# FFN 1 of an encoder layer: at which finished product each weight split and each sum of weights is issued, and one sum made from another

### What is the reference?

```python
D_MODEL = 1024; SEQ = 1024; FFN_HIDDEN = 2816

def swiglu(x, w1, w2):
    z = x @ w1
    return (jax.nn.silu(z[..., :FFN_HIDDEN]) * z[..., FFN_HIDDEN:]) @ w2

def reference(x, ...):
    h = x
    h = h + MACARON * rms_norm(swiglu(rms_norm(h, ffn1_norm_pre[0]), ffn1_w1[0], ffn1_w2[0]), ffn1_norm_post[0])
    ...   # token mixer, FFN 2, per-layer embedding: the change touches none of them
    return h
```

### Which lines change?

Three things change. Weight splits on ScalarE get an additional wait for a named product (`SPLIT_AFTER`) or a named down step (`NEXT_AFTER`), sums on GpSimd likewise (`SUM_AFTER`), and the orders of ScalarE and VectorE are rewritten so that no weight split stands between `outs_x` and `product_second` of any unit. `product_second` stands before `hidden` of the first half in a group's first unit. T2 is made from T3 (T2 = T3 + B11), which takes one of five GpSimd sums out of each unit; T3 is now made before T2.

```diff
@@ -127,7 +127,7 @@
 ITEMS = 2 * PRODUCTS + 4
 SLOTS = 7
 QUARTERS = ("B11", "B22", "B12", "B21")
-SUMS = ("T1", "T2a", "T2", "T3", "T4")
+SUMS = ("T1", "T3", "T2", "T4")
 TURNS = [(x, b) for b in range(4) for x in ("A11", "A12")] + \
     [("A22", 0), ("S1", 0), ("A22", 1), ("S1", 1), ("S3", 0), ("A22", 2), ("S1", 2), ("S3", 1), ("A22", 3), ("S1", 3),
      ("S3", 2), ("S3", 3)] + [(x, b) for x in ("S2", "S4") for b in range(4)]
@@ -140,6 +140,13 @@
 def item_of(u, right):
     order = product_order(u)
     return ITEMS * (u // 2) + PRODUCTS * (u % 2) + [RIGHT[x] for x in order].index(right)
+SPLIT_AFTER = {6: 0, 7: 0, 8: 1, 9: 2, 10: 3, 11: 7, 12: 7, 13: 8, 14: 8, 15: 9, 16: 10, 17: 11}
+NEXT_AFTER = {0: 1, 1: 2, 2: 3, 3: 5, 4: 6}
+SUM_AFTER = {"T1": 1, "T3": 4, "T4": 7}
 
 
 def down_item(g, h, j):
@@ -693,8 +700,8 @@
             for b in range(4):
                 s1(b)
                 s3(b)
-                if b < 2:
-                    unit_sums(pool, 0, SUMS[3 + b:4 + b])
+                if b == 1:
+                    unit_sums(pool, 0, SUMS[3:])
 
         def start_turns(pe, first, last):
             for i in range(first, last):
@@ -810,6 +817,10 @@
                     act.wait_ge(*quarter_uses(QUARTERS.index(right), g, i // PRODUCTS))
                 else:
                     act.wait_ge(*sum_done(u, right))
+            if i in SPLIT_AFTER and m >= SLOTS:
+                act.wait_ge(f1_done, 2 * PRODUCTS * g + SPLIT_AFTER[i] + 1)
+            elif i in NEXT_AFTER and g:
+                act.wait_ge(y_done, NB * (g - 1) + NEXT_AFTER[i])
             nc.scalar.activation(item_hi[:, m % SLOTS, :], item_source(m), ACT.Copy).then_inc(f1_hi, 1)
 
         def item_lo_dve(dve, m):
@@ -817,8 +828,11 @@
             g, i = divmod(m, ITEMS)
             if i < 2 * PRODUCTS:
                 u = 2 * g + i // PRODUCTS
-                if RIGHT[product_order(u)[i % PRODUCTS]] in ("T1", "T3", "T4"):
-                    dve.wait_ge(*sum_done(u, RIGHT[product_order(u)[i % PRODUCTS]]))
+                right = RIGHT[product_order(u)[i % PRODUCTS]]
+                if right in ("T1", "T4"):
+                    dve.wait_ge(*sum_done(u, right))
+                elif right == "T3":
+                    dve.wait_ge(*sum_done(u, "T2"))
             nc.vector.tensor_tensor(item_lo[:, m % SLOTS, :], item_source(m), item_hi[:, m % SLOTS, :].bitcast(F32),
                                     ALU.subtract).then_inc(f1_lo, 1)
 
@@ -826,27 +840,31 @@
 
             b11, b22, b12, b21 = (quarter[n][:, :] for n in range(4))
             for name in names:
+                slot = item_f[:, item_of(u, name) % SLOTS, :]
+                if u % 2:
+                    if name in SUM_AFTER:
+                        pool.wait_ge(f1_done, PRODUCTS * (u - 1) + SUM_AFTER[name] + 1)
+                elif u and name == "T1":
+                    pool.wait_ge(y_done, NB * (u // 2 - 1) + 1)
+                if name != "T2" and item_of(u, name) >= SLOTS:
+                    pool.wait_ge(*item_left(item_of(u, name) - SLOTS))
                 if name == "T1":
                     pool.wait_ge(*quarter_uses(0, u // 2, u % 2))
                     pool.wait_ge(*quarter_uses(2, u // 2, u % 2))
-                    out, first, second, op = item_f[:, item_of(u, "T1") % SLOTS, :], b12, b11, ALU.subtract
-                elif name == "T2a":
+                    out, first, second, op = slot, b12, b11, ALU.subtract
+                elif name == "T3":
                     pool.wait_ge(*quarter_uses(1, u // 2, u % 2))
+                    out, first, second, op = slot, b22, b12, ALU.subtract
+                elif name == "T2":
+                    pool.wait_ge(*sum_done(u, "T3"))
                     if u:
                         pool.wait_ge(f1_lo, item_of(u - 1, "T2") + 1)
                         pool.wait_ge(*sum_done(u - 1, "T4"))
-                    out, first, second, op = t2_f[:, :], b22, b12, ALU.subtract
-                elif name == "T2":
-                    pool.wait_ge(*sum_done(u, "T2a"))
-                    out, first, second, op = t2_f[:, :], t2_f[:, :], b11, ALU.add
-                elif name == "T3":
-                    out, first, second, op = item_f[:, item_of(u, "T3") % SLOTS, :], b22, b12, ALU.subtract
+                    out, first, second, op = t2_f[:, :], item_f[:, item_of(u, "T3") % SLOTS, :], b11, ALU.add
                 else:
                     pool.wait_ge(*quarter_uses(3, u // 2, u % 2))
                     pool.wait_ge(*sum_done(u, "T2"))
-                    out, first, second, op = item_f[:, item_of(u, "T4") % SLOTS, :], b21, t2_f[:, :], ALU.subtract
-                if name in RIGHT.values() and name != "T2" and item_of(u, name) >= SLOTS:
-                    pool.wait_ge(*item_left(item_of(u, name) - SLOTS))
+                    out, first, second, op = slot, b21, t2_f[:, :], ALU.subtract
                 nc.gpsimd.tensor_tensor(out, first, second, op).then_inc(f1_sum, 1)
 
         def load_quarter(sp, n, g, i):
@@ -859,7 +877,7 @@
                     u = 2 * bg + bi
                     if QUARTERS[n] != "B12":
                         sp.wait_ge(f1_lo, item_of(u, QUARTERS[n]) + 1)
-                    sp.wait_ge(*sum_done(u, "T4" if QUARTERS[n] == "B21" else "T3"))
+                    sp.wait_ge(*sum_done(u, "T4" if QUARTERS[n] == "B21" else "T2"))
             if i < 2:
                 u = 2 * g + i
                 low, gated = int(QUARTERS[n][1]) - 1, int(QUARTERS[n][2]) - 1
@@ -907,41 +925,46 @@
             nc.scalar.activation(hid_hi[:, par, cols], hid_f[:, par, cols], ACT.Copy).then_inc(hhi_ready, 1)
 
         def ffn1_act(act):
-            def next_hi(g, e):
-                if g < GROUPS - 1 or e + 6 < 2 * PRODUCTS:
-                    item_hi_act(act, ITEMS * g + e + 6)
-            def unit(g, i):
-                u, e = 2 * g + i, PRODUCTS * i
+            def his(g, first, last):
+                for i in range(first, last):
+                    if i < ITEMS and ITEMS * g + i < ITEMS_ALL:
+                        item_hi_act(act, ITEMS * g + i)
+            def gates(u):
+                gates_act_unit(act, u, 0)
+                gates_act_unit(act, u, 1)
+            for g in range(GROUPS):
+                u = 2 * g
                 if u:
+                    his(g, 5, 6)
                     p1_keep(act, u)
-                    next_hi(g, e)
+                    his(g, 6, 9)
                     p5_keep(act, u)
-                next_hi(g, e + 1)
-                next_hi(g, e + 2)
-                next_hi(g, e + 3)
+                else:
+                    his(g, 7, 9)
+                his(g, 9, 11)
                 if u:
                     p7_keep(act, u)
-                next_hi(g, e + 4)
-                if u == UNITS - 1:
+                gates(u)
+                hid_hi_act(act, u, 0)
+                p1_keep(act, u + 1)
+                his(g, 11, 12)
+                hid_hi_act(act, u, 1)
+                his(g, 12, 13)
+                p5_keep(act, u + 1)
+                his(g, 13, 17)
+                p7_keep(act, u + 1)
+                his(g, 17, 18)
+                if g == GROUPS - 1:
                     split_hi(act, 0)
                     split_hi(act, 1)
-                gates_act_unit(act, u, 0)
-                gates_act_unit(act, u, 1)
-                next_hi(g, e + 5)
-                hid_hi_act(act, u, 0)
-                next_hi(g, e + 6)
-                if u == UNITS - 1:
+                gates(u + 1)
+                hid_hi_act(act, u + 1, 0)
+                if g == GROUPS - 1:
                     split_hi(act, 2)
-                hid_hi_act(act, u, 1)
-            for g in range(GROUPS):
-                unit(g, 0)
-                unit(g, 1)
-                if g < GROUPS - 1:
-                    for e in range(2 * PRODUCTS, ITEMS):
-                        next_hi(g, e)
+                hid_hi_act(act, u + 1, 1)
+                his(g + 1, 0, 5)
             split_hi(act, 3)
 
         def ffn1_dve(dve):
@@ -993,35 +1016,39 @@
                 dve.wait_ge(y_added, NB * (g - 1) + units(g - 1).index((h, pair)) + 1)
                 nc.vector.tensor_tensor(dst, dst, src, ALU.add).then_inc(y_added, 1)
 
-            def next_lo(g, e):
-                if e + 5 < ITEMS - (4 if g == GROUPS - 1 else 0):
-                    item_lo_dve(dve, ITEMS * g + e + 5)
+            def los(g, first, last):
+                for i in range(first, last):
+                    if ITEMS * g + i < ITEMS_ALL:
+                        item_lo_dve(dve, ITEMS * g + i)
 
             for g in range(GROUPS):
-                for u in (2 * g, 2 * g + 1):
-                    e = PRODUCTS * (u % 2)
-                    for i in range(4):
-                        next_lo(g, e + i)
-                    outs(u)
-                    next_lo(g, e + 4)
-                    if u == UNITS - 1:
-                        split_lo(dve, 0)
-                    outs_x(u)
```

(35 more changed lines are left out.)

### Where does the old version spend its time?

How to read it: one execution, slowest core, us unless ns; L and a number is a source line. 1 busy time by engine, 2 the same in 40 slices (tenths; PEclk the granted TensorE clock), 3 DMA queues, 4 the chain that set the end, 5 groups by cost and what they waited for, 6 DMA issues and landing times.

```text
span 1153.0 us, 13424 instructions; the slowest of 8 cores (1138.4 to 1153.0 us)
## 1 busy us (share of the span) xinstructions
PE 1064.6 (92%) x4913; PEld 876.9 (76%) x4913; DVE 770.2 (67%) x924; ACT 502.3 (44%) x781; POOL 326.4 (28%) x217
## 2 busy tenths in 40 slices
PE   4789999999999999999999997889789899788996
PEld 3678888888888888888888885688567788566885
DVE  5956474656555656464655646984977845689987
ACT  5632323242322323241424234654374645566886
POOL 2621222131313121222222212555244410634000
PEclk9989999999999999999999999989889899899999
DMA  6021112111111111121212125375144477978993
GB/s 200 22 82 46 55 47 65 46 53 49 55 54 50 43 56 55 40 71 37 73 37 65 46 81 175 113 192 199 55 117 145 148 210 220 352 250 264 319 319 134
DMA packets 105265, 133.71 MB, mean 116 GB/s; under 512 B 6346, under 2 KB 62720, under 8 KB 105200
## 3 DMA queue, kind: packets, MB, share of 16 engines
q1 hardware_dynamic: 102208, 122.77, 34.2%
q0 software_dynamic: 2992, 10.08, 3.0%
HBM read 128.11 MB, written 4.72 MB: 115 GB/s over the span
## 4 chain that ended last, share of the span: by engine, by line
PE 70%; DVE 17%; DMA 5%; ACT 3%; issue 3%; POOL 2%; SPq 0%; DVEq 0%; ACTq 0%; POOLq 0%
PE acc L427 22%; PE acc L429 21%; PE acc L428 21%; DVE w_lo L413 3%; DVE keys L1415 2%; DMA gain<-ple_norm_post 1%; DMA gain_b<-mix_norm_pre 1%; DVE item_lo L822 1%; DVE yacc L1105 1%; DMA w_raw<-ffn_w 1%; ACT w_hi L409 1%; DVE hid_lo L981 1%; DMA x_in<-x 1%; PE acc L1572 1%; DVE p_x L956 1%
## 5 line engine op out<-in xcount | busy, mean ns | idle before, releaser
L413 DVE TENSOR_TENSOR w_lo<-w_raw,w_hi 128x1024 fp32r<-128x1024 f32 x123 | 172.1, 1419 | 43.5 <-ACT w_hi L409 40.8
L409 ACT ACTIVATE w_hi<-w_raw 128x1024 fp32r<-128x1024 f32 x152 | 158.4, 1056 | 75.9 <-PE acc L429 63.1
L850 POOL TENSOR_TENSOR item_f<-quarter,quarter 128x512 f32<-128x512 f32 x44 | 57.4, 1304 | 333.4 <-PE acc L429 317.7
L427 PE MATMUL acc<-S_hi,item_hi 128*128 128x512 f32 x352 | 137.4, 390 | 0.7 <-DVE S_lo L634 0.7
L428 PE MATMUL acc<-S_lo,item_hi 128*128 128x512 f32 x352 | 137.0, 389 | 0.0
L429 PE MATMUL acc<-S_hi,item_lo 128*128 128x512 f32 x352 | 137.0, 389 | 0.0
L994 DVE TENSOR_TENSOR yacc<-yacc,acc 128x1024 f32<-128x1024 f32 x80 | 97.3, 1219 | 55.3 <-PE acc L429 55.1
L427 PE MATMUL acc<-item_hi,hid_hi 128*128 128x512 f32 x320 | 125.3, 392 | 4.7 <-DVE hid_lo L981 4.7
L429 PE MATMUL acc<-item_hi,hid_lo 128*128 128x512 f32 x320 | 124.6, 389 | 0.0
L428 PE MATMUL acc<-item_lo,hid_hi 128*128 128x512 f32 x320 | 124.6, 389 | 0.0
L427 PE MATMUL acc<-A_hi,item_hi 128*128 128x512 f32 x264 | 104.7, 397 | 4.8 <-ACT p_x L884 3.2
(11 more groups left out here) (354 smaller groups left out, 2244.5 us busy)
## 6 DMA issues: line engine op xcount, KB each, us to landing
w_raw<-ffn_w SPq DMA_DIRECT2D x68, 512.0 KB, 7.2
quarter<-ffn_w SPq DMA_DIRECT2D x128, 256.0 KB, 3.0
w_raw<-w_in SPq DMA_DIRECT2D x46, 512.0 KB, 5.5
x_in<-x SPq DMA_DIRECT2D x8, 512.0 KB, 10.5
u_dram<-yacc POOLq DMA_DIRECT2D x8, 512.0 KB, 14.2
w_raw<-u_dram SPq DMA_DIRECT2D x8, 512.0 KB, 6.5
w_raw<-w_branch_mlstm SPq DMA_DIRECT2D x8, 512.0 KB, 12.7
w_raw<-w_out SPq DMA_DIRECT2D x8, 512.0 KB, 13.8
```

Source lines behind the costliest of these rows:

```text
L409: nc.scalar.activation(w_hi[:, b % SPLIT, :], w_raw[raw_slot(b)][:, :], ACT.Copy).then_inc(whi_ready, 1)
L413: nc.vector.tensor_tensor(w_lo[:, b % SPLIT, :], w_raw[raw_slot(b)][:, :], w_hi[:, b % SPLIT, :].bitcast(F32), ALU.subtract).then_inc(wlo_ ...
L427: nc.tensor.matmul(acc, a_hi, b_hi, start=first, stop=False, skip_group_check=more)
L850: nc.gpsimd.tensor_tensor(out, first, second, op).then_inc(f1_sum, 1)
```

### What were the times without the change?

| | |
|---|---|
| median of two runs | 1153.73 us (1153.53 to 1153.93) |
| the profiled execution | 1154.83 us, span 1153.0 us on its slowest core (core 4) |
| spans of the eight cores | 1138.4 to 1153.0 us |
| mean granted TensorE clock | 0.974 (core 4) to 0.982 |
| TensorE (PE) busy | 1064.6 us, 92% of the span |
| VectorE (DVE), ScalarE (ACT), GpSimd (POOL) busy | 67%, 44%, 28% |
| share of the chain that ended last | PE 70%, DVE 17%, DMA 5%, ACT 3%, issue 3%, POOL 2% |

### What did the forecast say?

TensorE was taken to set the pace in FFN 1, so only its waits could be regained: 4.7 + 1 + 2.2 + 2 + 1 = 10.9 us, giving 1143 us, range 1136 to 1150.

### Did it help?

The edit saved 0.76% of the run time.

The changed kernel takes 0.9924 of the time of the kernel before, with a 95% interval of 0.9906 to 0.9941: 8.8 us less of 1153.7 us, between 6.8 and 10.8 us, so about 1145 us. The median of eleven runs is 1147.1 us, and that of ten runs of the kernel before 1153.74 us; these medians also hold disturbed runs, which the ratio leaves out. The profiled execution took 1142.45 us.

The account below looks back on a forecast made before the run.

Parts of the forecast that it names:

- First step: FFN 1, ends of groups: ten TensorE waits for the hidden block's low part vanish, 4.7 us, plus about 1 us restart.
- Second step: End of FFN 1's first unit: 2.2 of 3.2 us waiting for a copy saved, 2 us from half clock afterwards.
- Third step: Start: one weight sum less ahead of GpSimd's input sums, 1 us off TensorE's 4.0 us wait.
- I expect no new wait: FFN 1: the added waits name products ending several us before a block is wanted, so they cost nothing.
- 3 us either way: Later, unchanged stages: FFN 1's gain passes through, give or take 3 us where the clock falls elsewhere.

### Why the forecast of 1143 us, 10.9 us less, held, and which of its steps did not

The kernel before took 1153.7 us; the forecast was 1143 us (1136 to 1150). The changed kernel takes 0.9924 of the time before (0.9906 to 0.9941), 8.8 us less, about 1145 us. The range held, and the gain came out a fifth smaller than forecast. One step, that no wait would be added, was wrong. Where a unit or a group is spoken of below, a unit is 84 matmuls in seven products, and a group is two units and eight down steps, 264 matmuls in all; its period is the time from one group's first matmul to the next one's.

**The main cause of the gain** is the changed set of GpSimd sums, T3 ahead of T2 and T2 made from T3. With this part alone, in the kernel before, the time was 0.9895 of it (0.9846 to 0.9943), and the last unit's last matmul started 9.3 us earlier (mean of eight cores), against 7.7 us for the whole change. It takes the sums away from the groups' ends, because T3 has to wait for a slot that comes free in the middle of the down steps and T2 follows it. There they had run beside the VectorE steps that TensorE waits for: a weight split took 1.38 us and the hidden block's low part 1.18 us; with the sums gone both take 0.69 us. That is 1.18 us off this chain, more than the 0.74 us that TensorE lost in each group. The new sums leave out one sum and move the rest, and no run tells these two apart; nor was the change run without its new sums. The Trainium skill, "SBUF — State Buffer", section "SBUF: two separate sides", says that VectorE and GpSimd share one pair of ports under an exclusive lock, and that VectorE needs it when both its inputs lie in SBUF. The trace agrees: the combining step that reads one input from PSUM took 0.67 us while a sum ran beside it, and the next, with both inputs in SBUF, took 1.18 us.

**First step: the wait at the groups' ends vanishes, 4.7 us and 1 us for the slow restart.** The wait is gone on every core. The step put it down to the split that stood in the chain, stretched by the sums, and named both edits. The two were not worth the same: with the split alone moved the period of a group fell from 60.58 to 60.16 us, 0.42 of the 0.74 us, and what was left went with the low part of the hidden block, still stretched to 1.70 us by a sum. With the sums alone changed the period fell to 59.84 us, which is TensorE's bare pace of 264 matmuls at 0.2267 us, though the split still stood in the chain. So the weight lay on the sums, where the step had put the split first. The size was low: the gap is 0.74 us per group counted from matmul start to matmul start, 7.4 us in ten groups and not 5.7, since the profile counts idle time only behind a matmul's drawn end.

**Second step: the wait for the copy of the second unit's first product, 2.2 us, and the half clock behind it, 2 us.** The mechanism was right. The copy stood on ScalarE behind work that needed the second half of the hidden block. The second unit's first 24 matmuls took 1.5 us less on average and its other 60 matmuls 1.4 us less. With the copy put back behind the hidden block the wait was 2.5 us on all eight cores instead of 1.2 us on most, the clock fell on all eight, and the units ended 2.0 us later. On core 4, from which both terms were taken, the two stretches did become 2.0 and 2.7 us shorter; the average is smaller because on six of the eight cores the fall had lasted 3.4 us and not 6.8 us, and because two cores of the changed kernel, with waits of 1.9 and 2.1 us, still show it. The place of the copy was not the only thing that counted: with the sums alone changed and the copy where it had been, the wait was already 2.1 us on average instead of 3.0 us, against 1.4 us in the changed kernel.

**Third step: 1 us at the start, for one sum less.** The second unit began 0.5 us earlier on average. TensorE's wait for GpSimd's input sums did fall from 4.0 to 1.4 us on core 4, but part of it moved to VectorE's input blocks, which follow in the same chain (3.8 us on core 4 for them, 2.3 us before).

**The step that failed: "I expect no new wait".** It looked at when each weight block is wanted, and there the margin is indeed several microseconds. It did not look at what stands behind the blocks in ScalarE's order. In a group's first unit the new order puts the split of T1, the next unit's sum, ahead of the copy of P5, the second product. T1 comes from GpSimd only after that product, so ScalarE stood idle for 2.55 us with the copy behind it, and the fourth product, which needs the PSUM bank that the copy empties, began late: 0.32 us in each of ten groups, 3.2 us. With the copy put ahead of that split the period fell from 60.16 to 59.84 us and the units ended 3.5 us earlier, at 0.989 of the time before (0.982 to 0.996). The waits on named products are hardly to blame: with them taken out the period was still 60.10 us. T1 could not have come much earlier in any case, as its slot is freed by the same product.

**The sum.** Up to the end of the units the eight cores gained 7.7 us on average: 0.5 at the start, 1.5 and 1.4 in the second unit, 4.2 in the groups (7.4 gained, 3.2 given back), each rounded. Behind it, in unchanged code, the profile shows 2.0 us less; the stretches of half clock fall elsewhere there in each execution, and the forecast had allowed 3 us either way for it. That the total still came near the forecast is in part luck: in the groups' term two errors of opposite sign met, +1.7 us from the size of the gap and -3.2 us from the new wait, and the 2.0 us behind the units made up for part of what the second and third steps fell short, 1.3 and 0.5 us.

### What carries over to other kernels?

When a queue of small works is rewritten, ask for each item not only whether its result is in time, but what it holds up behind it in the same engine's order; a copy that frees a PSUM bank for TensorE belongs ahead of every item that waits for a third engine. Where VectorE and GpSimd both work from SBUF, first move the GpSimd work away from VectorE's critical chain: here a dependency between two sums did more than all waits on named products. And measure TensorE's losses from start to start of its matmuls, as a start that comes 0.2 us late, ten times over, stood in no list of waits here.

### What did the runs show of the hardware that was not expected?

**Pauses and the clock.** How long TensorE paused near 70 us went with whether its clock fell to half (1.2 GHz) afterwards. In the changed kernel six cores paused for 1.2 to 1.3 us and kept the full clock, and the two that paused for 1.9 and 2.1 us fell for 3.4 us. With the copy put back all eight paused for 2.5 us and all eight fell. With the sums alone changed, one core paused for 2.1 us and did not fall while another with 2.1 us did; the two that paused for 1.2 us kept the clock and the four with 2.3 to 3.4 us fell. Without the named waits the pauses were 1.9 to 2.3 us, and three of eight cores fell. With the copy of P5 put ahead of the split, seven cores paused for 1.2 to 1.4 us and kept the clock, and one paused for 2.0 us and fell. So 1 us off such a pause can be worth 2 us or more, and pauses of about 2 us went either way. The length is not all that counts: in a later stage of the kernel before, TensorE of core 4 paused for 2.6 us, up to 1033.9 us, at a granted clock of 1.00, and went on at 1.00.

**VectorE beside a GpSimd sum.** VectorE's 128x512 steps with both inputs in SBUF did not just run slower beside a sum; they ended a fixed time after it. Between 80 and 690 us of the changed kernel, 320 of them on the eight cores began while a sum ran, and every one ended 0.55 us after the end of that sum; the 1918 that met no sum took 0.68 to 0.70 us. In the kernel before, on core 4, the weight split of 1.38 us ended at 270.51 us, 0.54 us after the sum that ended at 269.97 us. The 80 steps of the changed kernel that read one input from PSUM and overlapped a sum took 0.69 us. So what such a step loses depends on how much of the sum is left when it starts; the longest in the changed kernel took 1.31 us. This overlap is still there in the changed kernel; it costs nothing where TensorE does not wait for the step.
